# Issuing the gather of the V row ahead of the gather of the U row in each pair

## Chip, cores and metric

One NeuronCore of a Trainium2 chip. The metric is the device time of one execution in microseconds (us), as the median over runs. In what follows TensorE is PE, VectorE DVE, ScalarE ACT, GpSimd POOL and SyncE SP in the rows of the profile; "SPq", "POOLq" and the like are the engines' sequencers where they issue.

## What is computed

One step of a decoder layer over 1024 prompt tokens and 8 x 8 sample tokens: a mixing part (projections, dilated window attention, short convolution) and then a retrieval of experts. The change lies in the second:

```
def peer(x, w_query, sub_keys, expert_u, expert_v):
    ...
        v1, i1 = lax.top_k(s1, PEER_TOPK)
        v2, i2 = lax.top_k(s2, PEER_TOPK)
        ...
        top_s, top_pos = lax.top_k(cand, PEER_TOPK)
        eidx = jnp.take_along_axis(cidx, top_pos, axis=-1)
        gate = jax.nn.softmax(top_s, axis=-1)
        act = jnp.einsum('td,thkd->thk', xb, expert_u[eidx], preferred_element_type=jnp.float32)
        coef = (gate * jax.nn.gelu(act)).astype(xb.dtype)
        return jnp.einsum('thk,thkd->td', coef, expert_v[eidx])
```

For each token and each of 8 heads, 16 experts of 16,384 are chosen (`eidx`). Their rows of `expert_u` (1024 float32 each) are multiplied with the token's row and summed to one number; after gelu and the gate that number is the coefficient of the row of `expert_v` with the same index, and all weighted rows of a token are added up.

## The kernel before

The tokens lie in 9 tiles of 128 rows, one token per partition (the sample tile holds its 64 tokens twice, with half of the experts in each copy). One **job** is one head of one tile: 72 jobs, each with 16 chosen experts per token (8 in the sample tile). For each expert place k of job s there is a **U row**, a tile of 128 x 1024 float32 that holds for each token its own row of `expert_u`, and a **V row** of the same form from `expert_v`. Over all jobs there are 1088 of each kind. A row comes by one indirect DMA that GpSimd issues with 128 indices: `gather_u` (L863) into one of U = 9 buffers `uring`, `gather_v` (L873) into one of V = 8 buffers `vring`.

What is done with them, job by job:

- VectorE chooses the experts of a job (L1960 to L2009), and signals `named` when the indices are written. It does so a job or more ahead.
- VectorE multiplies each U row with the token tile and sums (`dot`, L2033). `u_used` counts these, and frees the buffer.
- After the last dot product of job s, VectorE works out the job's coefficients (`coefs`, L2056 to L2073, with an exponential on ScalarE in between, L1698), and ScalarE makes of each coefficient column a diagonal tile of 128 x 128 (`spread`, L1649).
- While job s+1 has its dot products, the V rows of job s are weighed: TensorE multiplies some with their diagonal tiles and sums in PSUM (`weigh`, L1251), VectorE scales and adds the others (`add_row`, L2049). Up to job 55 VectorE has the odd places k, from job 56 on the places 2, 5, 8, 11 and 14; TensorE has the rest. `v_weighed` and `v_added` free the buffers.

GpSimd's program after its setup is one loop over s. In step s it waits for the names of job s, and then for each k issues the gather of U row k of job s and the gather of V row k of job s-1. `gather_u` waits for the dot product 9 U rows earlier, `gather_v` for the weighing 8 V rows earlier. GpSimd executes in order, so a gather that waits holds all those behind it.

Beside this runs the mixing part of the following tiles as a background: on TensorE, VectorE and ScalarE its pieces are taken in a fixed order, up to a limit that depends on the job and on k (`pace.up_to(limit(s, ...))`), so that it is spread evenly over the jobs until the last segment of tiles is done. Its weights come by DMAs on the queue of SyncE (L711, L715 and others) into three blocks `w`, and its results pass through four PSUM banks `psB`.

Of the kernel before, what the change touches and what calls it, by code (L numbers as in the profile page):

```python
# [249 lines left out]
def width(s):  # L250
    return TOPK // 2 if s // HEADS == PS else TOPK


def rows_before(s):

    return TOPK * s - TOPK // 2 * min(max(s - PS * HEADS, 0), HEADS)
# [184 lines left out]
def peer(nc, io):  # L441
    with ExitStack() as ctx:
# [398 lines left out]
        @block.gpsimd  # L841
        def _(pool):
            pool.memset(eps, EPS).then_inc(eps_set, 1)
            pool.dma_start(mod, io["b_ada"].broadcast_to([NQ, 6 * D])).then_inc(ada_in, 16)
            pool.dma_start(gains[:, 0, :], io["norm1_g"].broadcast_to([NQ, D])).then_inc(ada_in, 16)
            pool.dma_start(gains[:, 1, :], io["norm2_g"].broadcast_to([NQ, D])).then_inc(ada_in, 16)
            pool.wait_ge(mod_done, 1)
            pool.dma_start(io["mod"][:, 0:2 * D], mod[:, 0:2 * D]).then_inc(mod_stored, 16)
            pool.wait_ge(mod_stored, 16)
            pool.dma_start(maskf, io["pmask"]).then_inc(mask_in, 16)  # L850
            pool.wait_ge(ident_in, 16)
            pool.tensor_copy(identb[:], ident[:]).then_inc(mask_set, 1)
            pool.wait_ge(mask_in, 16)
            pool.tensor_copy(mask[:], maskf).then_inc(mask_set, 1)
            pool.wait_ge(mod_done, 2)
            pool.dma_start(io["mod"][:, 2 * D:], mod[:, 2 * D:]).then_inc(mod_stored, 16)
            pool.wait_ge(mod_stored, 32)

            def gather_u(s, k):
                r = rows_before(s) + k  # L860
                if r >= U:
                    pool.wait_ge(u_used, r - U + 1)
                pool.indirect_dma_start(  # L863
                    out=uring[:, r % U, :], out_offset=None, in_=io["expert_u"],
                    in_offset=bass.IndirectOffsetOnAxis(ap=idx[:, s % 4, k:k + 1], axis=0)).then_inc(u_in[r % U], 16)

            def gather_v(s, k):
                r = rows_before(s) + k
                if r - V in on_pe:
                    pool.wait_ge(v_weighed, on_pe[r - V] + 1)  # L870
                if r - V in on_dve:
                    pool.wait_ge(v_added, on_dve[r - V] + 1)
                pool.indirect_dma_start(  # L873
                    out=vring[:, r % V, :], out_offset=None, in_=io["expert_v"],
                    in_offset=bass.IndirectOffsetOnAxis(ap=idx[:, s % 4, k:k + 1], axis=0)).then_inc(v_in[r % V], 16)

            for s in range(JOBS + 1):
                if s < JOBS:
                    pool.wait_ge(named, s + 1)
                for k in range(TOPK):  # L880
                    if s < JOBS and k < width(s):
                        gather_u(s, k)
                    if s and k < width(s - 1):
                        gather_v(s - 1, k)

        @block.tensor
        def _(pe):
# [1302 lines left out]
```

## Time and profile before

| | |
|---|---|
| median of 3 runs | 4041.44 us (4032.77 to 4041.45) |
| profiled execution | 4040.72 us, of which the span 4038.9 us |
| TensorE (PE) busy | 3164.6 us, 78% |
| VectorE (DVE) busy | 2901.7 us, 72% |
| GpSimd (POOL) busy | 2241.4 us, 55% |
| ScalarE (ACT) busy | 665.0 us, 16% |
| DMA packets | 1458.83 MB, mean 361 GB/s |
| of these GpSimd's gathers (queue q0) | 1142.49 MB, 73.3% of 16 engines' span |
| of these the queue of SyncE (q1) | 267.84 MB, 21.3% |

The share of an engine is an average over stages with different limits, so it is read by stretches. Before some 340 us there are no gathers; to about 3200 us the background runs beside them; after that the jobs have the engines almost alone. An indirect DMA stands in two places: as the time that GpSimd takes to issue it, and as the time from issue to landing of its bytes.

### The profile page before, as it was taken

Reading aid. Unit: us, or ns where it says so; the run is one execution under the profiler, and the core shown is the slowest. Engines: PE = TensorE matmul, PEld = TensorE weight load, DVE = VectorE, ACT = ScalarE, POOL = GpSimd, SP = SyncE. Lnnn points to the kernel's source line nnn. Section 1 sums busy time; section 2 is a strip of 40 time slices with the busy share of each in tenths; the row PEclk is TensorE's granted clock in tenths of the full one; section 3 lists DMA queues with packets and bytes.
Section 4 is the critical chain, followed back from the end, with each engine's and each line's share of the span. In section 5 each row is a group of like instructions: output and inputs, shape, how many; then the busy total and the mean of one; then the engine's idle time right before and its main releaser. Section 6 shows DMA issues by size and latency. Waiting matters only on the chain.

```text
span 4038.9 us, 35766 instructions
## 1 busy us (share of the span) xinstructions
PE 3164.6 (78%) x10390; PEld 1806.9 (45%) x10406; DVE 2901.7 (72%) x6586; ACT 665.0 (16%) x1867; POOL 2241.4 (55%) x2189
## 2 busy tenths in 40 slices
PE   5987989889988898889887776669876765566565
PEld 2575757655544455654453443335444431122222
DVE  1115565678798877678779777668677888887897
ACT  0012121221022211221102221111111110010111
POOL 0002333456566755655656566556557677777775
PEclk8988979999998899999997788879988887788988
DMA  6989979999999999999999999999999999999998
GB/s 204 280 252 327 306 267 321 355 389 396 380 381 347 362 376 366 376 397 382 401 378 372 348 356 362 361 357 371 375 365 405 404 406 409 405 401 409 408 373 318
DMA packets 670924, 1458.83 MB, mean 361 GB/s; under 512 B 53745, under 2 KB 378737, under 8 KB 670705
## 3 DMA queue, kind: packets, MB, share of 16 engines
q0 software_dynamic: 313648, 1142.49, 73.3%
q1 hardware_dynamic: 316596, 267.84, 21.3%
q10 hardware_dynamic: 40488, 46.22, 3.3%
q8 instruction: 87, 1.43, 0.1%
q14 instruction: 105, 0.86, 0.1%
HBM read 1422.53 MB, written 33.83 MB: 361 GB/s over the span
## 4 chain that ended last, share of the span: by engine, by line
DMA 15%; PE 9%; POOL 9%; DVE 8%; SPq 5%; issue 5%; ACT 1%; ACTq 0%; POOLq 0%; DVEq 0%
DMA peer_vring<-in_expert_v,peer_idx 9%; POOL peer_uring L863 5%; POOL peer_vring L873 4%; PE peer_psA L1251 4%; SPq L715 3%; DMA peer_uring<-in_expert_u,peer_idx 2%; DVE peer_uring L2033 2%; DMA peer_w<-keys_turned 1%; DVE peer_acc L2049 1%; PE peer_psB L1143 1%; PE peer_psB L1164 1%; DMA peer_w<-in_w_attn_o 1%; DMA peer_w<-in_w_in 1%; PE peer_psB L1036 1%; SPq L198 1%
## 5 line engine op out<-in xcount | busy, mean ns | idle before, releaser
L873 POOL DMA_INDIRECT peer_vring<-in_expert_v,peer_idx x1088 | 1116.2, 1026 | 1071.3 <-PE peer_psA L1251 789.9
L1251 PE MATMUL peer_psA<-peer_vring,peer_diag 128*128 128x512 f32 x2336 | 1291.0, 691 | 478.4 <-DMA peer_vring<-in_expert_v,peer_idx 320.4
L2033 DVE CUSTOM_DVE_ANT_0 peer_uring<-peer_uring,peer_psH 128x1024 f32<-128x1024 f32 x1088 | 1319.0, 1212 | 305.0 <-DMA peer_uring<-in_expert_u,peer_idx 299.8
L863 POOL DMA_INDIRECT peer_uring<-in_expert_u,peer_idx x1088 | 1119.5, 1029 | 503.4 <-issue 296.8
L1251 PEld LDWEIGHTS peer_psA<-peer_vring,peer_diag 128*128 128x128 f32 x2336 | 475.9, 217 | 1113.6 <-issue 938.3
L2049 DVE SCALAR_TENSOR_TENSOR peer_acc<-peer_vring,peer_coef,peer_acc 128x1024 f32<-128x1024 f32 x495 | 636.4, 1286 | 78.0 <-DMA peer_vring<-in_expert_v,peer_idx 72.1
L1220 PE MATMUL peer_psB<-peer_w,peer_hT 128*128 128x256 f32 x1152 | 280.7, 401 | 31.2 <-DMA peer_w<-in_w_query 30.5
L1036 PE MATMUL peer_psB<-peer_w,peer_hT 128*128 128x384 f32 (+1 forms) x864 | 294.5, 496 | 1.3 <-issue 0.7
L1143 PE MATMUL peer_psB<-peer_hT,peer_w 128*128 128x128 f32 (+3 forms) x1152 | 276.7, 399 | 18.4 <-DMA peer_w<-in_w_in 18.4
L1164 PE MATMUL peer_psB<-peer_hT,peer_w 128*128 128x128 f32 (+3 forms) x1024 | 255.4, 405 | 27.5 <-DMA peer_w<-in_w_attn_o 27.5
L1220 PEld LDWEIGHTS peer_psB<-peer_w,peer_hT 128*128 128x128 f32 x1152 | 232.5, 204 | 92.4 <-DMA peer_w<-in_w_query 34.9
L1143 PEld LDWEIGHTS peer_psB<-peer_hT,peer_w 128*128 128x128 f32 x1152 | 200.2, 194 | 101.0 <-issue 20.0
L1164 PEld LDWEIGHTS peer_psB<-peer_hT,peer_w 128*128 128x128 f32 x1024 | 181.6, 197 | 102.4 <-DMA peer_w<-in_w_attn_o 32.1
L1036 PEld LDWEIGHTS peer_psB<-peer_w,peer_hT 128*128 128x128 f32 (+1 forms) x864 | 161.2, 189 | 129.2 <-issue 42.0
L1698 ACT ACTIVATE peer_g<-peer_g 128x16 f32<-128x16 f32 (+1 forms) x72 | 15.5, 215 | 1104.8 <-DVE peer_g L2063 1104.8
L1649 ACT ACTIVATE peer_diag<-peer_ident,peer_coef 128x128 f32<-128x128 f32 x584 | 178.3, 387 | 54.5 <-DVE peer_coef L2073 54.5
L1193 PE MATMUL peer_psB<-peer_w,peer_mT 128*128 128x384 f32 (+3 forms) x432 | 132.1, 463 | 6.2 <-DVE peer_mT L1917 3.7
L1913 DVE TENSOR_TENSOR peer_arena<-peer_arena,peer_psB 128x128 f32<-128x128 f32 (+3 forms) x64 | 27.6, 435 | 143.7 <-PE peer_psB L1164 140.8
L1075 PE MATMUL peer_psB<-peer_w,peer_mT 64*128 64x256 f32 (+3 forms) x272 | 120.5, 527 | 3.0 <-issue 1.1
L1098 PE MATMUL peer_psB<-peer_w,peer_arena 128*128 128x64 f32 x648 | 97.5, 308 | 24.3 <-ACT peer_arena L1511 24.1
L1098 PEld LDWEIGHTS peer_psB<-peer_w,peer_arena 128*128 128x128 f32 x648 | 96.1, 227 | 41.9 <-issue 31.9
L1193 PEld LDWEIGHTS peer_psB<-peer_w,peer_mT 128*128 128x128 f32 (+1 forms) x432 | 81.4, 190 | 60.3 <-issue 19.2
(201 smaller groups left out, 2743.6 us busy)
## 6 DMA issues: line engine op xcount, KB each, us to landing
peer_w<-in_w_in SPq DMA_DIRECT2D x136, 512.0 KB, 10.7
peer_w<-in_w_in SPq DMA_DIRECT2D x24, 1536.0 KB, 15.1
peer_w<-in_w_query SPq DMA_DIRECT2D x32, 1024.0 KB, 17.2
peer_w<-in_w_ada SPq DMA_DIRECT2D x16, 1536.0 KB, 7.9
peer_uring<-in_expert_u,peer_idx POOLq DMA_INDIRECT x1088, 9.7
peer_vring<-in_expert_v,peer_idx POOLq DMA_INDIRECT x1088, 9.6
peer_w<-in_w_conv_o SPq DMA_DIRECT2D x32, 384.0 KB, 12.8
peer_w<-in_w_o SPq DMA_DIRECT2D x8, 1536.0 KB, 8.9
```

The lines of the kernel that those rows point to most:

```text
L863: pool.indirect_dma_start(out=uring[:, r % U, :], out_offset=None, in_=io["expert_u"], in_offset=bass.IndirectOffsetOnAxis(ap=idx[:, s % 4 ...
L873: pool.indirect_dma_start(out=vring[:, r % V, :], out_offset=None, in_=io["expert_v"], in_offset=bass.IndirectOffsetOnAxis(ap=idx[:, s % 4 ...
L1036: last = pe.matmul(dst[0:R, 0:WQKV], hT[:, k, i * P:i * P + R], wv[:, k, :], start=(k == 0), stop=(k == DC - 1))
L1098: last = pe.matmul(bank(key_o)[:, 0:HD], pT[:, t_slot[g, it, b] % 2, (at % 4) * P:(at % 4 + 1) * P], vv[:, kb, col:col + HD], start=(at == ...
L1143: last = pe.matmul(dst[:, 0:m], wv[:, k, part, :], hT[:, k, 0:m], start=(k == 0), stop=(k == DC - 1))
L1164: last = pe.matmul(dst[:, 0:m], wv[:, KC_AT[q] + k, :], src[:, k, 0:m], start=(k == 0), stop=(k == KC[q] - 1))
L1193: last = pe.matmul(dst[0:R, 0:e - a], mT[:, k, i * P:i * P + R], wv[:, k, :], start=(k == 0), stop=(k == DC - 1))
L1220: last = pe.matmul(dst[:, 0:KD], hT[:, k, j * P:(j + 1) * P], wv[:, k, :], start=(k == 0), stop=(k == DC - 1))
L1251: last = pe.matmul(psA[:, c * 512:(c + 1) * 512], diag[:, a % DG, :], vring[:, r % V, c * 512:(c + 1) * 512], start=first, stop=False, ski ...
L1649: act.activation(diag[:, a % DG, :], ident[:], ACT.Copy, scale=coef[:, s % 4, k:k + 1]).then_inc(diag_set, 1)
L2033: dve.tensor_tensor_reduce(uring[:, r % U, :], uring[:, r % U, :], psH[:], 1.0, 0.0, ALU.mult, ALU.add, act_[:, k:k + 1]).then_inc(u_used, 1)
L2049: dve.scalar_tensor_tensor(out=acc[:], in0=vring[:, r % V, :], scalar=c, in1=acc[:], op0=ALU.mult, op1=ALU.add).then_inc(v_added, 1)
```

## The change

In the loop of GpSimd the two calls of a pair change places. The call of `gather_v` now stands first.

```diff
--- before.py
+++ after.py
@@ -878,10 +878,10 @@
                 if s < JOBS:
                     pool.wait_ge(named, s + 1)
                 for k in range(TOPK):
+                    if s and k < width(s - 1):
+                        gather_v(s - 1, k)
                     if s < JOBS and k < width(s):
                         gather_u(s, k)
-                    if s and k < width(s - 1):
-                        gather_v(s - 1, k)
 
         @block.tensor
         def _(pe):
```

No other instruction of any engine is moved; TensorE, VectorE, ScalarE and SyncE have the same rows in the same order.

GpSimd at the end of the first job and the start of the second (L863 is the gather of a U row, L873 that of a V row, L854 and L856 the end of the setup):

```order
 L854 CAST peer_mask<-peer_vring 128x1920
 L856 DMA mod_rows<-peer_uring 9x4096
-L863 DMA peer_uring<-in_expert_u,peer_idx 128x1024 x17
+L863 DMA peer_uring<-in_expert_u,peer_idx 128x1024 x16
+L873 DMA peer_vring<-in_expert_v,peer_idx 128x1024
+L863 DMA peer_uring<-in_expert_u,peer_idx 128x1024
 L873 DMA peer_vring<-in_expert_v,peer_idx 128x1024
 L863 DMA peer_uring<-in_expert_u,peer_idx 128x1024
```

The sixteen U rows of the first job stand as before; then V row 0 of the first job comes ahead of U row 0 of the second, and from there the kinds alternate.

GpSimd at the end of the program:

```order
 L873 DMA peer_vring<-in_expert_v,peer_idx 128x1024
 L863 DMA peer_uring<-in_expert_u,peer_idx 128x1024
-L873 DMA peer_vring<-in_expert_v,peer_idx 128x1024 x9
+L873 DMA peer_vring<-in_expert_v,peer_idx 128x1024 x8
 L442 UNCONDITIONAL_BRANCH
```

The last U row now stands behind the V row of its pair, so that eight V rows, not nine, follow it.

## Rows read from the trace of the kernel before

**Rows 1.** The page, 40 slices: DMA busy tenths, and GB/s moved.

```profile
DMA  6989979999999999999999999999999999999998
GB/s 204 280 252 327 306 267 321 355 389 396 380 381 347 362 376 366 376 397 382 401 378 372 348 356 362 361 357 371 375 365 405 404 406 409 405 401 409 408 373 318
```

**Rows 2.** Stretches: length, busy time of each engine, TensorE clock, DMA share, GB/s.

```profile
1200.00:1600.00 400.00, 353.53 (x1140) 198.13 (x1145) 311.37 (x691) 85.49 (x225) 242.38 (x236) 0.91 1.00 370
2400.00:2800.00 400.00, 284.93 (x944) 155.02 (x943) 286.07 (x612) 70.20 (x218) 228.41 (x220) 0.85 1.03 362
3200.00:3600.00 400.00, 246.12 (x487) 102.07 (x485) 354.73 (x784) 41.59 (x136) 305.73 (x301) 0.79 1.02 404
```

**Rows 3.** Timeline of GpSimd, late part: start, duration, instruction, idle before it.

```profile
3340.23 0.94 POOL L863 DMA_INDIRECT peer_uring<-in_expert_u,peer_idx  x1 [0.30 <-issue]
3341.47 0.94 POOL L873 DMA_INDIRECT peer_vring<-in_expert_v,peer_idx  x1 [0.31 <-issue]
```

**Rows 4.** Waits, whole span: waiter, awaited, total us, times, longest us.

```profile
POOL peer_vring L873 <- PE peer_psA L1251: 789.9, 190, 26.1
PE peer_psA L1251 <- DMA peer_vring<-in_expert_v,peer_idx: 320.4, 141, 7.5
DVE peer_uring L2033 <- DMA peer_uring<-in_expert_u,peer_idx: 299.8, 264, 13.0
PE peer_psA L1251 <- ACT peer_diag L1649: 141.6, 41, 10.0
DVE peer_acc L2049 <- DMA peer_vring<-in_expert_v,peer_idx: 72.1, 127, 3.4
POOL peer_uring L863 <- DVE peer_act L2033: 63.6, 110, 13.1
```

**Rows 5.** Timeline of GpSimd, a hold in the middle part.

```profile
1055.98 1.28 POOL L863 DMA_INDIRECT peer_uring<-in_expert_u,peer_idx  x1 [0.31 <-issue]
1069.79 1.28 POOL L873 DMA_INDIRECT peer_vring<-in_expert_v,peer_idx  x1 [12.53 <-PE peer_psA L1251]
1071.38 0.94 POOL L863 DMA_INDIRECT peer_uring<-in_expert_u,peer_idx  x1 [0.30 <-issue]
```

**Rows 6.** Pieces of the chain: its first, and in at V, out at U.

```profile
1918.53 1.20 DVE peer_acc L2049
...
2352.70 0.94 POOL peer_vring L873
...
2357.09 10.07 DMA peer_uring<-in_expert_u,peer_idx
...
2401.96 0.94 POOL peer_vring L873
...
2406.45 11.24 DMA peer_uring<-in_expert_u,peer_idx
...
2613.96 0.94 POOL peer_vring L873
...
2617.76 12.63 DMA peer_uring<-in_expert_u,peer_idx
...
3128.60 0.98 POOL peer_vring L873
...
3137.47 18.21 DMA peer_uring<-in_expert_u,peer_idx
```

**Rows 7.** Pieces of the chain: in at U, out at V, first and last of eleven.

```profile
3020.86 0.94 POOL peer_uring L863
...
3996.32 1.84 POOL peer_uring L863
...
4000.95 5.98 DMA peer_vring<-in_expert_v,peer_idx
```

**Rows 8.** Gathers from issue to landing, of U (L863) and of V (L873).

```profile
DMA to landing us min/median/max: 4.2/9.7/27.3
...
DMA to landing us min/median/max: 4.1/9.6/27.1
```

## Prediction

> **What bounds the kernel now.** I read the slices of the page first, then a table of stretches, then the waits of the whole span, and last the chain of waits in pieces. The slices [rows 1] show the 16 DMA engines busy at nine tenths in nearly every slice from the seventh on, while the bytes per second go from 318 to 409 GB/s. The stretches [rows 2] say the same in another form: the DMA share is 1.00 to 1.03, and in 3200 to 3600 us GpSimd issues 301 gathers at 404 GB/s. One gather is 128 rows of 4 KB, 524,288 bytes, so at that rate it occupies the DMA engines for 524,288 / 404,000 = **1.30 us**, and a pair (one U, one V) for 2.6 us. The other engine near its limit is TensorE: 353.5 of 400 us busy in 1200 to 1600 us, 246.1 in 3200 to 3600 us.
>
> Where GpSimd itself stands: in the late part it issues without a pause, 0.94 us for a gather and 0.30 us between two [rows 3], which is 1.24 us and a little less than the 1.30 us that the bytes need. So there the transfers set the pace. In the earlier part it is held up, and always in front of a V gather: the waits [rows 4] put 789.9 us (190 times) on V rows that TensorE has not yet weighed, because a ring of 8 V rows is full. In front of U gathers it waited 63.6 us for the dot products, 110 times, mostly the 0.30 us that lie between any two issues, so the ring of 9 U rows is hardly ever what stops it. [Rows 5] show such a hold: a V gather waits 12.53 us, and the U gather behind it comes 1.59 us later.
>
> **The change part by part.** Nothing is added or taken away: 1088 U and 1088 V gathers stay. Since the two kinds alternate through all jobs, swapping them in each pair leaves U, V, U, V, ... as it was. Only the partners shift: in front of V row k of the job before there now stands U row k-1 and no longer U row k. The order of the other engines' instructions and of the queue of SyncE is the same. I cost each place where the shift can be felt.
>
> Start: V row 0 of the first job goes before U row 0 of the second. Both stood behind the same wait for the job's indices before, so neither is held by a new wait; I take 0, and at most one gather, 1.3 us, either way.
>
> End: the last U row is issued one gather later, behind one V row, and the 8 V rows after it stay. The last coefficients can come at most 1.3 us later, and V rows then land while they are worked out. I take 0, at most 1.3 us more.
>
> Late part (from about 3200 us): the stream of gathers is bound by bytes. Each U row lands one gather later and each V row one gather sooner, once; a phase, not a rate. The consumers wait for either kind already [rows 4]: TensorE 320.4 us for V rows, VectorE 299.8 us for U rows and 72.1 us for V rows. I take 0. The cover is the steady DMA queue; if GpSimd began to wait in front of a V row for more than the queue holds, each such time would cost the part not covered.
>
> Middle part (from about 700 to 3200 us): here GpSimd stands in front of a full V ring, and what it has issued beyond that point counts. Before, U row k was already under way when V row k had to wait; now U row k goes out right behind it and lands where U row k+1 landed, one pair or 2.6 us later in the stream. This costs time only where the chain of waits enters the stream of gathers at a released V row and leaves it at a U row. In the pieces of the chain, which go back to 1918.5 us, I count four such crossings [rows 6], at 2352.70, 2401.96, 2613.96 and 3128.60 us. Each becomes longer by two gathers: 4 x 2.6 = **10.4 us**. Crossings that enter and leave at a V row have the same number of gathers in between as before and cost 0. The opposite crossing, in at a U row and out at a V row, gets shorter by two gathers; there are eleven, from 3020.86 to 3996.32 us [rows 7], so at most 11 x 2.6 = 28.6 us of gain. I take 0 of it, because nearly all of these U gathers come 0.30 us after the instruction before them, the least gap there is [rows 3]: they were not really held, and the stream is bound by bytes. For the stretch before 1918.5 us the chain shows nothing; the nearest row is that TensorE is busy for 353.5 of 400 us there [rows 2], so a U row that comes later is mostly hidden behind its matrix products. I take 0, at most another 10.4 us.
>
> How late a row lands is measured: 4.2 us from issue at the least, 9.7 us in the median for U and 9.6 us for V [rows 8], and 10.1 to 18.2 us in the four crossings [rows 6]. So some 9.7 / 1.30 = 7 gathers or their like are ahead of a new one in the queue, and the order of issue decides when a row lands. The Trainium skill (DMA: Bandwidth & Descriptors, "Anatomy of one DMA — SWDGE (gpsimd) path") fits one such transfer as about 2.0 us and its bytes at 436 GB/s. Worked out from that page's figures, an estimate, a gather would land 3.2 us after its issue, and with 9 U rows in the ring one place more or less would then cost nothing, a time of 4040.7 us. The trace does not agree: its median is three times that, since the page's figure is for a transfer with no others ahead of it, so I keep the 10.4 us.
>
> Sum: the profiled execution took 4040.7 us (span 4038.9 us and 1.8 us around it), 0.7 us under the median of the three runs shown, 4041.4 us, which lie between 4032.8 and 4041.5 us. 4040.7 + 10.4 = 4051.1 us, rounded to **4051 us**, 0.24% over the median. About 0.3%, 12 us, is what a measurement of this kernel can tell from no change, so this is "no change that can be measured", with a lean to slower.
>
> **The rivals.**
>
> *Slower, through the coefficients.* The place is the end of each job. The last dot product of a job needs the last U row; the coefficients follow, ScalarE makes the diagonal tiles, TensorE weighs the first V row, and that sets free the ring slot for V row 8. TensorE waits for these tiles 41 times, 141.6 us [rows 4]. It decides wherever the last U row lands only when VectorE asks for it; then each of these 41 waits grows by one gather (1.3 us) to one pair (2.6 us): 53 to 107 us, so 4094 to 4147 us. For it speaks that VectorE waits for U rows 264 times [rows 4]. Against it: where TensorE is busy with its projections the tiles are ready in time, and where bytes are the limit a hold is made up from the queue.
>
> *Faster, V rows sooner.* If the eleven opposite crossings are real holds, their 28.6 us come back, and with the 10.4 us still paid the time is 4040.7 - 28.6 + 10.4 = 4022 us, or 4012 us if the four crossings vanish as well. For it speaks that V is what both GpSimd (789.9 us) and TensorE (320.4 us) wait for [rows 4]. Against it: a V gather held by its full ring is released by TensorE at the same moment in either order.
>
> *Nothing at all.* The change may not do what it says: seen from the stream, only one place at the start and one at the end differ, and with a saturated queue the shift is a phase. Then 4040.7 us; it falls into "no change" as the forecast does.
>
> **How the numbers follow.** No change is 0.46: 0.32 for the forecast and 0.14 for "nothing at all". Slower through the coefficients or through more crossings before 1918.5 us than I took (4051.1 + 10.4 = 4061.5 us and up): 0.39. Faster: 0.15. The likeliest case alone reaches from 4033 to 4054 us. To hold the time 8 times in 10 the range takes in the faster rival's middle, 4022 us, and the slower one's lower half, to 4105 us; what is left out is the upper half of the slower rival (about 0.12) and the far end of the faster (about 0.07).
>
> **What would show it.** Right: the waits of VectorE for U rows grow above 299.8 us, those of VectorE's sums for V rows fall below 72.1 us, GpSimd's wait in front of V rows stays within some tens of us of 789.9 us, the DMA share in the three stretches stays 1.00 or above, and the late part has its 300 gathers in 400 us. The slower rival shows as TensorE's wait for the diagonal tiles well above 141.6 us, with GpSimd's wait for V rows up by as much. The faster one shows as a clearly smaller wait of TensorE for V rows than 320.4 us, with the middle part shorter. I am wrong if the time changes by over 12 us while these waits stay as they are.

## The result, and the profile after

| | before | after |
|---|---|---|
| median | 4041.44 us (4032.77 to 4041.45, 3 runs) | 4084.96 us (4081.59 to 4089.74, 3 runs) |
| ratio to before | | 1.0119, 95% interval 1.0100 to 1.0138 |
| profiled execution | 4040.72 us, span 4038.9 us | 4089.74 us, span 4087.9 us |

The change makes the kernel 1.2% slower by the ratio (40 to 56 us, by its interval); the two medians lie 44 us apart. That lies in the stated range and beyond the 4051 us that were forecast; the forecast of "no change" was wrong, the lean was right.

Where the time went can be read from the coefficients, which close each job (L2073 of VectorE, one per job). The rows are from the timeline of VectorE: job 8, job 24, job 47 and the last job, 71. Before:

```profile
982.37 0.18 DVE L2073 TENSOR_TENSOR peer_coef<-peer_g,peer_gates 128x16 f32<-128x16 f32 x1
...
1869.17 0.17 DVE L2073 TENSOR_TENSOR peer_coef<-peer_g,peer_gates 128x16 f32<-128x16 f32 x1
...
3140.95 0.17 DVE L2073 TENSOR_TENSOR peer_coef<-peer_g,peer_gates 128x16 f32<-128x16 f32 x1
...
4011.22 0.17 DVE L2073 TENSOR_TENSOR peer_coef<-peer_g,peer_gates 128x8 f32<-128x8 f32 x1
```

and after:

```profile
986.90 0.17 DVE L2073 TENSOR_TENSOR peer_coef<-peer_g,peer_gates 128x16 f32<-128x16 f32 x1
...
1890.09 0.17 DVE L2073 TENSOR_TENSOR peer_coef<-peer_g,peer_gates 128x16 f32<-128x16 f32 x1
...
3184.67 0.17 DVE L2073 TENSOR_TENSOR peer_coef<-peer_g,peer_gates 128x16 f32<-128x16 f32 x1
...
4061.43 0.17 DVE L2073 TENSOR_TENSOR peer_coef<-peer_g,peer_gates 128x8 f32<-128x8 f32 x1
```

The kernel is 4.5 us behind at job 8, 20.9 us at job 24, 43.7 us at job 47 and 50.2 us at the last coefficients; the spans differ by 49.0 us. So 39.2 of these 50.2 us are lost in the middle part, 6.5 us from job 47 to job 71, and 4.5 us before job 8. This is one trace against one: a few us at a single job are no result.

The middle part as one stretch, from job 7 to job 47, by the table of stretches (columns as in [rows 2]), before and after:

```profile
930.00:3142.00 2212.00, 1802.56 (x5894) 1029.14 (x5909) 1708.98 (x3789) 410.90 (x1152) 1336.05 (x1288) 0.89 1.01 374
```

```profile
930.00:3185.00 2255.00, 1821.51 (x5912) 1034.28 (x5910) 1705.05 (x3793) 411.04 (x1150) 1340.74 (x1289) 0.88 1.00 367
```

VectorE and GpSimd have the same work: VectorE is busy for 1709 and 1705 us, GpSimd for 1336 and 1341. TensorE is busy for 1803 and 1822 us, at a granted clock of 0.89 and 0.88 in the mean. The stretch is 43 us longer, and the bytes per second go from 374 to 367 GB/s while the DMA share hardly moves, 1.01 to 1.00.

The waits of the whole span after the change, against [rows 4]:

```profile
POOL peer_vring L873 <- PE peer_psA L1251: 817.1, 190, 26.3
DVE peer_uring L2033 <- DMA peer_uring<-in_expert_u,peer_idx: 486.8, 388, 14.0
...
PE peer_psA L1251 <- DMA peer_vring<-in_expert_v,peer_idx: 255.9, 117, 8.6
...
PE peer_psA L1251 <- ACT peer_diag L1649: 212.7, 46, 12.4
...
DVE peer_acc L2049 <- DMA peer_vring<-in_expert_v,peer_idx: 4.4, 3, 3.2
```

VectorE waits for U rows 486.8 us where it was 299.8, 388 times where it was 264. Its sums no longer wait for V rows: 4.4 us, where it was 72.1. Both together: 491.2 against 371.9 us, 119 us more. GpSimd's wait in front of V rows is nearly what it was (817.1 and 789.9 us). The hold of [rows 5] is there too, after the change (timeline of GpSimd):

```profile
1067.56 1.27 POOL L863 DMA_INDIRECT peer_uring<-in_expert_u,peer_idx  x1 [0.30 <-issue]
1081.41 1.27 POOL L873 DMA_INDIRECT peer_vring<-in_expert_v,peer_idx  x1 [12.59 <-PE peer_psA L1251]
1082.99 0.94 POOL L863 DMA_INDIRECT peer_uring<-in_expert_u,peer_idx  x1 [0.30 <-issue]
```

It looks the same, 12.59 us where it was 12.53. But the U gather at 1067.56 us is that of U row 9, and row 10 goes out at 1082.99; before, row 10 was the one at 1055.98, ahead of the hold.

The chain of waits after the change, as the page sums it up:

```profile
DMA peer_uring<-in_expert_u,peer_idx 7%; POOL peer_vring L873 5%; POOL peer_uring L863 5%; PE peer_psA L1251 4%; DMA peer_vring<-in_expert_v,peer_idx 2%; DVE peer_uring L2033 2%; SPq L711 2%; SPq L715 2%; DVE peer_acc L2049 2%; PE peer_psB L1164 1%; DMA peer_w<-in_w_attn_o 1%; DMA peer_w<-in_w_in 1%; DMA peer_w<-keys_turned 1%; PE peer_psB L1143 1%; PE peer_psB L1036 1%
```

The page of the kernel before has 9% for the landing of V rows and 2% for that of U rows; now U has 7% and V 2%. In the chain's pieces, which go back to 1937.9 us after the change, the crossings that enter at a V gather and leave at a U row are 15, where they were 4 [rows 6]. The first and the last of them:

```profile
2099.79 0.95 POOL peer_vring L873
...
4050.68 0.94 POOL peer_vring L873
...
4051.93 6.30 DMA peer_uring<-in_expert_u,peer_idx
```

### The profile page after: what moved, and what is told of

Its sections match the earlier page's. It is cut to its first block, busy times and chain, and to the rows that moved or that the text cites. A ratio compares the mean times of both kernels' runs of the same rounds, so it can differ in the third digit from the quotient of the medians.

```text
span 4087.9 us, 35781 instructions
## 1 busy us (share of the span) xinstructions
PE 3181.3 (78%) x10406; PEld 1813.7 (44%) x10406; DVE 2891.7 (71%) x6586; ACT 666.1 (16%) x1867; POOL 2253.9 (55%) x2189
## 4 chain that ended last, share of the span: by engine, by line
DMA 14%; POOL 10%; PE 9%; DVE 8%; issue 6%; SPq 5%; ACT 1%; ACTq 0%; DVEq 0%; POOLq 0%
DMA peer_uring<-in_expert_u,peer_idx 7%; POOL peer_vring L873 5%; POOL peer_uring L863 5%; PE peer_psA L1251 4%; DMA peer_vring<-in_expert_v,peer_idx 2%; DVE peer_uring L2033 2%; SPq L711 2%; SPq L715 2%; DVE peer_acc L2049 2%; PE peer_psB L1164 1%; DMA peer_w<-in_w_attn_o 1%; DMA peer_w<-in_w_in 1%; DMA peer_w<-keys_turned 1%; PE peer_psB L1143 1%; PE peer_psB L1036 1%
## 5 line engine op out<-in xcount | busy, mean ns | idle before, releaser
L873 POOL DMA_INDIRECT peer_vring<-in_expert_v,peer_idx x1088 | 1120.0, 1029 | 1104.6 <-PE peer_psA L1251 817.1
L1251 PE MATMUL peer_psA<-peer_vring,peer_diag 128*128 128x512 f32 x2336 | 1301.3, 697 | 495.3 <-DMA peer_vring<-in_expert_v,peer_idx 255.9
L2033 DVE CUSTOM_DVE_ANT_0 peer_uring<-peer_uring,peer_psH 128x1024 f32<-128x1024 f32 x1088 | 1322.1, 1215 | 493.5 <-DMA peer_uring<-in_expert_u,peer_idx 486.8
L863 POOL DMA_INDIRECT peer_uring<-in_expert_u,peer_idx x1088 | 1128.2, 1037 | 503.1 <-issue 307.8
L1251 PEld LDWEIGHTS peer_psA<-peer_vring,peer_diag 128*128 128x128 f32 x2336 | 481.6, 219 | 1134.2 <-issue 882.1
L2049 DVE SCALAR_TENSOR_TENSOR peer_acc<-peer_vring,peer_coef,peer_acc 128x1024 f32<-128x1024 f32 x495 | 635.9, 1285 | 4.5 <-DMA peer_vring<-in_expert_v,peer_idx 4.4
L1649 ACT ACTIVATE peer_diag<-peer_ident,peer_coef 128x128 f32<-128x128 f32 x584 | 178.6, 390 | 54.7 <-DVE peer_coef L2073 54.7
L1111 PE MATMUL peer_psB<-peer_ident,peer_arena 128*128 128x128 f32 x324 | 64.6, 337 | 60.8 <-ACT peer_arena L1492 57.7
```

What stands on the lines that cost most here:

```text
L863: pool.indirect_dma_start(out=uring[:, r % U, :], out_offset=None, in_=io["expert_u"], in_offset=bass.IndirectOffsetOnAxis(ap=idx[:, s % 4 ...
L873: pool.indirect_dma_start(out=vring[:, r % V, :], out_offset=None, in_=io["expert_v"], in_offset=bass.IndirectOffsetOnAxis(ap=idx[:, s % 4 ...
L1251: last = pe.matmul(psA[:, c * 512:(c + 1) * 512], diag[:, a % DG, :], vring[:, r % V, c * 512:(c + 1) * 512], start=first, stop=False, ski ...
L1649: act.activation(diag[:, a % DG, :], ident[:], ACT.Copy, scale=coef[:, s % 4, k:k + 1]).then_inc(diag_set, 1)
L2033: dve.tensor_tensor_reduce(uring[:, r % U, :], uring[:, r % U, :], psH[:], 1.0, 0.0, ALU.mult, ALU.add, act_[:, k:k + 1]).then_inc(u_used, 1)
L2049: dve.scalar_tensor_tensor(out=acc[:], in0=vring[:, r % V, :], scalar=c, in1=acc[:], op0=ALU.mult, op1=ALU.add).then_inc(v_added, 1)
```

## The experiments

The theories are named by letters in what was expected. The **lead** of the U rows is the number of them that are out beyond the V row whose weighing GpSimd awaits in front of the full V ring: 8 before the change, 7 after it. **A**: the loss comes through the last U rows of a job (last dot product, coefficients, diagonal tiles, first weighing). **B**: every dot product comes later in the middle part; in the form **B1**: what counts is how many U rows are out when GpSimd is held in front of a full V ring. **C**: a V row ahead of a U row costs something in every pair, in all stages. **D**: VectorE asks for the rows of a pair in the other order than they land. All ratios are to runs of the kernel before on the same chip, with 95% intervals, and the microseconds beside a ratio are its share of some 4040 us. Runs whose edit adds three lines show L2036 for L2033, L2052 for L2049 and L1254 and L1652 for L1251 and L1649; the run with the U stream further ahead shows 13 lines more.

### Which stage, and which pairs

The edit, here with the condition of the first run:

```diff
                 for k in range(TOPK):
+                    v_first = s < 48
+                    if v_first and s and k < width(s - 1):
+                        gather_v(s - 1, k)
                     if s < JOBS and k < width(s):
                         gather_u(s, k)
-                    if s and k < width(s - 1):
+                    if not v_first and s and k < width(s - 1):
                         gather_v(s - 1, k)
```

> V row first in jobs 0 to 47 only, U row first from job 48 on. Where the loss was found in the middle part (theories A and B: U rows that come a pair later while GpSimd is held in front of a full V ring): the whole loss, +38 to +46 us over the kernel before. Theory C (a V row ahead of a U row costs a little in every pair, wherever it stands): 752 of 1088 pairs, so +30 us.

Measured: 4074.08 us, ratio 1.0094 (1.0075 to 1.0114), +38 us. At the low end of A and B; C's 30 us (1.0075) is at the very edge.

```diff
+                    v_first = s >= 48
```

> V row first from job 48 on only. Theories A and B: 0 to +6 us, since there the bytes set the pace and GpSimd is not held. Theory C: 336 of 1088 pairs, +13 us.

Measured: 4039.81 us, ratio 1.0006 (0.9993 to 1.0019). In the late part the order costs nothing that can be measured; C, with 13 us, is out.

```diff
+                    v_first = k >= 14
```

> V row first only in the last two pairs of each job (k = 14 and 15), in all jobs. Theory A (the loss comes through the job's last U rows: last dot product, coefficients, diagonal tiles, first weighing): most of the loss, +25 to +45 us. Theory B (every dot product comes later and with it VectorE's share of the background; the last rows are not special): 2 of 16 of it, +5 us. Theory C: +5 us.

Measured: 4045.42 us, ratio 1.0013 (0.9998 to 1.0028), +5 us.

```diff
+                    v_first = k < 14
```

> V row first in the pairs k = 0 to 13, U row first in the last two of each job. Theory A: little, 0 to +12 us, since the last U rows go out as before. Theories B and C: 14 of 16 of the loss, +38 us.

Measured: 4077.32 us, ratio 1.0102 (1.0083 to 1.0120), +41 us. With the run before it this is the end of theory A: the end of the job is as before the change, and nearly the whole loss is there. The waits say it once more. TensorE's wait for the diagonal tiles and VectorE's wait for U rows, first of the run with k = 14 and 15, then of that with k = 0 to 13:

```profile
DVE peer_uring L2036 <- DMA peer_uring<-in_expert_u,peer_idx: 345.6, 286, 13.6
...
PE peer_psA L1254 <- ACT peer_diag L1652: 214.7, 45, 12.6
```

```profile
DVE peer_uring L2036 <- DMA peer_uring<-in_expert_u,peer_idx: 454.3, 379, 8.0
...
PE peer_psA L1254 <- ACT peer_diag L1652: 124.5, 32, 10.0
```

214.7 us of wait for the tiles go with a loss of 0.1%, 124.5 us with one of 1.0%. That wait was 141.6 us before the change and 212.7 us after; by itself it is no sign of the loss.

```diff
+                    v_first = 8 <= k < 14
```

> V row first only in the pairs k = 8 to 13. In these, before the change, lies the long hold of the middle part (V row 10 behind TensorE's first piece of background; some two thirds of all time held). Theory B1: most of the loss, +25 to +43 us. If every pair counts alike: 6 of 16, +16 us.

Measured: 4053.48 us, ratio 1.0036 (1.0022 to 1.0050), +14 us. What B1 was made to expect here is wrong: the pairs around the long hold have no more than their share.

```diff
+                    v_first = k < 8
```

> V row first only in the pairs k = 0 to 7. If every pair counts alike, as the runs with k = 8 to 13 and k = 14 to 15 say: 8 of 16, +20 to +26 us, so that the three parts add up to the whole. If only the pairs around the long hold count: under +10 us.

Measured: 4057.34 us, ratio 1.0046 (1.0028 to 1.0064), +19 us. The three parts of a job, 8, 6 and 2 of 16 pairs, cost 0.46, 0.36 and 0.13%, together 0.95%, where the change cost 1.19% (1.00 to 1.38). Every place k counts about alike, so the loss is not tied to the place of the long hold.

### Lead or order: moving a buffer, and VectorE's own order

The loop of the change, with one buffer moved from the U ring to the V ring (only the line of the rings is shown):

```diff
-        U, V, K2 = 9, 8, 2 * KEYS
+        U, V, K2 = 8, 9, 2 * KEYS
```

> V row first everywhere, as in the change, but one buffer is moved from the U ring to the V ring (8 and 9). Theory B1 (what counts is how many U rows are out when GpSimd is held in front of a full V ring): V row j+9 is now held behind the weighing of row j, and U rows up to j+8 are out by then, as many as in the kernel before; so the loss is gone, 0 to +12 us over before. Theory D (with the V row directly ahead, VectorE's dot product waits for both transfers of a pair, at every place): the loss stays, +35 to +50 us.

Measured: 4043.15 us, ratio 1.0004 (0.9991 to 1.0018). The loss is gone though every V gather is still ahead of its U gather. This is what B1 says and D does not. But VectorE's waits are not those of the kernel before:

```profile
DVE peer_uring L2036 <- DMA peer_uring<-in_expert_u,peer_idx: 381.0, 325, 14.6
DVE peer_acc L2052 <- DMA peer_vring<-in_expert_v,peer_idx: 3.9, 3, 2.6
```

It still waits 81 us longer for U rows than before the change; only the sum with V rows, 384.9 us, is near the 371.9 us of the kernel before.

The same rings with the loop of the kernel before:

> The order of the kernel before, with rings of 8 U and 9 V rows. Theory B1: U rows up to j+9 are out when V row j+9 is held, one more than before; VectorE's waits for U rows in the middle part fall, and the time by 5 to 40 us, unless the shorter U ring takes it back (then GpSimd's wait for dot products grows from 63.6 us). Theory D: no change, within 8 us.

Measured: 4033.25 us, ratio 0.9986 (0.9973 to 0.9999). This is 0.14% faster than the kernel before, with an interval that just excludes no change: 6 us, the low end of what B1 expects and within the 8 us of D, so this run does not decide between them. VectorE's wait for U rows falls and GpSimd's wait for dot products grows, both as expected:

```profile
DVE peer_uring L2033 <- DMA peer_uring<-in_expert_u,peer_idx: 245.2, 237, 4.1
...
POOL peer_uring L863 <- DVE peer_act L2033: 138.4, 133, 12.9
```

The rings as before, and each U gather one pair ahead of where it was (only the new loop is shown; `us` is the list of all U rows in order, `next_u` issues the next of them, behind the wait for its job's indices, and `done` counts them):

```diff
+            for s, k in order:
+                if s < JOBS and k < width(s):
+                    target = us.index((s, k)) + 1 + (LEAD if s else 0)
+                    while done < min(target, len(us)):
+                        next_u()
+                if s and k < width(s - 1):
+                    gather_v(s - 1, k)
```

> Rings of 9 and 8 as before; the U stream is moved one pair further ahead, so that in front of V row k of the job before there stands U row k+1. Theory B1: as many U rows out at a hold as in the run with rings 8 and 9, so 5 to 40 us faster than before, if the U ring of 9 does not stop GpSimd (its wait for dot products then grows from 63.6 us). Theory D: no change, within 8 us.

Measured, with LEAD = 1: 4044.69 us, ratio 1.0011 (0.9996 to 1.0025). A miss for B1: no gain, which is what D expects here; D falls by the first run of this part and by the next one. VectorE's largest wait is now for the other kind of row:

```profile
DVE peer_acc L2062 <- DMA peer_vring<-in_expert_v,peer_idx: 407.5, 234, 9.6
```

For U rows it waits 1.6 us in all. With rings of fixed size, lead that is given to U is taken from V.

VectorE takes the V row first, too, on top of the change:

```diff
+                    if s and k < width(s - 1) and on_vector(s - 1, k):
+                        add_row(s - 1, k)
                     if s < JOBS and k < width(s):
                         dot(s, k)
-                    if s and k < width(s - 1) and on_vector(s - 1, k):
-                        add_row(s - 1, k)
```

> V row first as in the change, and VectorE too takes the V row first: the sum of V row k of the job before stands ahead of the dot product of U row k. Theory D (the loss is that VectorE asks for the rows of a pair in the other order than they land): the loss is gone or halved, +0 to +22 us over the kernel before. Theory B1 (the U rows have lost lead on the held V rows, whatever VectorE takes first): +30 to +50 us.

Measured: 4078.37 us, ratio 1.0092 (1.0072 to 1.0112), +37 us. D falls: the order in which VectorE asks hardly matters.

Last, the change and the kernel before, each with a U ring of 8 and the V ring of 8:

> The change with a U ring of 8 in place of 9, V ring 8. Theory B1: at a hold in front of V row k only U rows up to k-1 are out, so the ninth U buffer is idle there, and the time is that of the change within 12 us, +36 to +55 us over the kernel before. If the U ring is what limits (rival): clearly above that, over +60 us.

Measured: 4078.13 us, ratio 1.0096 (1.0077 to 1.0116), +39 us.

> The order of the kernel before with a U ring of 8 in place of 9, V ring 8. Theory B1: the order gives the lead, not the ninth buffer; 0 to +12 us over before. If the lead that the change lost is that one buffer (rival): the loss of the change, +35 to +50 us.

Measured: 4040.32 us, ratio 1.0002 (0.9990 to 1.0014). The ninth U buffer is worth nothing that can be measured in either order. From these rings of 8 and 8, one more V buffer alone takes V first from 1.0096 to 1.0004, and U first from 1.0002 to 0.9986. So it is the place of the U row against the V ring that decides: with a lead of 7 the kernel loses (1.0119, 1.0096), with 8 it does not (1, 1.0002, 1.0004), and with 9 little or nothing is won (0.9986, and 1.0011 where the lead was taken from V).

### All runs on one line each

VectorE's waits for gathered rows, U and V together, from the profiled execution of each run, beside the ratio of the times:

| run | waits, us | more than before, us | ratio |
|---|---|---|---|
| U first, rings 8 and 9 | 315.6 | -56 | 0.9986 |
| V first from job 48 | 366.9 | -5 | 1.0006 |
| U first, rings 8 and 8 | 369.0 | -3 | 1.0002 |
| before | 371.9 | 0 | 1 |
| V first, rings 8 and 9 | 384.9 | 13 | 1.0004 |
| V first, k = 14, 15 | 403.8 | 32 | 1.0013 |
| U one pair further ahead | 409.1 | 37 | 1.0011 |
| V first, k = 0 to 7 | 430.0 | 58 | 1.0046 |
| V first, k = 8 to 13 | 430.9 | 59 | 1.0036 |
| V first, k = 0 to 13 | 466.5 | 95 | 1.0102 |
| V first, sums first | 473.5 | 102 | 1.0092 |
| V first, rings 8 and 8 | 484.7 | 113 | 1.0096 |
| V first to job 47 | 485.1 | 113 | 1.0094 |
| V first (the change) | 491.2 | 119 | 1.0119 |

The time goes with this sum, roughly: up to some 37 us more are nearly hidden, and the change's 119 us stand beside 44 us of time. It is a reading made afterwards, and each sum is of one execution; that the waits cause the loss it does not show.

## Why the prediction was partly wrong

- **Late part: "a phase, not a rate", "I take 0".** Right. V first from job 48 on cost 0.06%, with no change well inside the interval. In the change's own profile the time lost from job 47 to the last coefficients is 6.5 us, and 5.3 us to the end of the span.
- **"Before, U row k was already under way when V row k had to wait; now U row k goes out right behind it."** Right as far as the place of the U row goes: one more buffer in the V ring gives the lead back, and the loss is gone with V still ahead. That the loss comes through the long holds themselves is not shown: the pairs k = 8 to 13 around the longest of them cost 0.36%, their share and no more.
- **"Four such crossings", "4 x 2.6 = 10.4 us", and 0 before 1918.5 us.** These two terms failed, together by a factor of four. Up to job 24, whose coefficients come at 1869.17 us before, 20.9 us were lost, where the prediction took 0 and at most 10.4; from there to job 47 another 22.8 us, where it took 10.4. The step that failed is to take the number of crossings from the chain of the kernel before. The chain is one path, and it begins at 1918.5 us; the chain of the kernel after has 15 crossings of that kind, and the landing of U rows has 7% of the span where it had 2%. The likely reading is that other paths ran beside the old chain, on which a U row landed just before it was needed, and that these came to the front; no run shows them one by one. The last four of the 15, from 3313.96 us on, lie in the late part, where the order costs nothing, so their number is no price either. Before 1918.5 us "a U row that comes later is mostly hidden behind its matrix products" rested on TensorE's busy time alone; VectorE's waits for U rows up to there go from 68.2 to 144.3 us.
- **A second count, in [rows 4], would have missed on the other side.** VectorE waited for U rows 264 times. One gather more for each is 264 x 1.3 = 343 us, one pair 686 us, where 44 us were lost. After the change there are 388 such waits and 187 us more of them: more waits (124) rather than longer ones, 1.14 us in the mean before and 1.25 us after. The sums' waits for V rows fall by 68 us, which leaves the 119 us of the table.
- **"A hold is made up from the queue", "the stream is bound by bytes".** Said of the places where bytes are the limit, and right for the late part (1.0006). The middle part looks alike by its DMA share and is not: there the share stood at 1.01 and 1.00 while the same bytes took 43 us longer, 374 against 367 GB/s. A full DMA share did not mean that the bytes set the pace.
- **The slower rival** named nearly the right time (4094 to 4147 us) by the wrong mechanism. One half of its sign came true, 212.7 us of wait for the diagonal tiles, 71 us more; the other, as much more of GpSimd's wait for V rows, did not (27 us). Late U rows at the end of the job alone cost 0.13%, and the run with nearly the whole loss had less of that wait than the kernel before. The range reached to 4105 us for this rival's lower half, so that the time lies in the range is in part luck: the forecast's own mechanism was given 4033 to 4054 us. What the prediction named beside this rival, more crossings before 1918.5 us than it took (4061.5 us and up), fits the 20.9 us lost up to job 24.
- **The signs.** Three of the five signs of being right came true (VectorE's waits for U rows 486.8 us, its sums' for V rows 4.4 us, GpSimd's in front of V rows 817.1 us); the DMA share in 1200 to 1600 us was 0.99, and the late part had 295 gathers in 400 us where it had 301. The waits showed the way in which the change works, not its size.
- **The faster rival** did not come: TensorE waited less for V rows (255.9 us against 320.4 us), and the time grew. Whether the opposite crossings were real holds no run tested.
- **The landing time.** The U rows' median from issue to landing is 9.7 us before [rows 8] and 9.2 us after. By the fit of the Trainium skill (DMA: Bandwidth & Descriptors, "Anatomy of one DMA — SWDGE (gpsimd) path") a gather would land 3.2 us after its issue, an estimate. The traces do not agree with that, nor does the measured 4085 us with the 4040.7 us that the prediction drew from it. The skill's fit is per DMA, and its section does not say what transfers ahead in a queue add; that these make the landing longer is the prediction's reading.

What stays open is how VectorE's waits become time. TensorE's wait for the diagonal tiles is not the way; that the background's pieces on VectorE come late and hold TensorE's banks was only argued, and no run took them apart. Open too is the part of TensorE's clock. The mean granted clock over a kernel's runs is 0.871 with the change and 0.873 to 0.876 in the other kernels that lose 0.36% or more, and 0.877 to 0.882 in the rest; in the middle stretch TensorE is busy 19 us longer (in 18 more recorded instructions). Whether the lower clock is a cause of the loss or comes from TensorE's waiting, no run separates. No run has more than 17 buffers in the two rings together.

## What to carry to other kernels

Where two streams of loads share one in-order issuing engine and one of them has the ring that fills, the place of the other stream at that point is its lead: issue the one that does not block first, and give a spare buffer to the ring that blocks. The price of a load that comes later could not be read from the kernel before: the crossings of the one chain that ended last gave 10.4 us, the waits that existed already 343 us or more, and 44 us were measured. What decided were runs with the load later in some pairs or some jobs alone, and with one buffer moved. That the DMA engines are fully busy by their share is no proof that they set the pace; look at their bytes per second too, and at what they move.

## What was not expected

The DMA engines' busy share does not tell how much they move: 1.05 at 400 GB/s and 1.01 at 266 GB/s can be seen around one hold of the kernel before, in the table of stretches (columns as in [rows 2]):

```profile
1040.00:1043.00 3.00, 2.20 (x7) 0.95 (x5) 0.63 (x2) 0.00 (x0) 2.39 (x3) 1.00 1.05 400
...
1070.00:1073.00 3.00, 3.00 (x11) 1.81 (x10) 2.93 (x8) 0.00 (x0) 2.39 (x3) 1.00 1.01 266
```

The second stretch comes just after the hold of [rows 5], when the gathers in flight had run out. By the DMA view of these two stretches, the first is gathers for 94.0% of the engines' time (302 packets, 1.11 MB), the second SyncE's queue for 100.2% (1568 packets, 0.79 MB): some 3.7 KB a packet against 0.5 KB. So a share of 1 goes with fewer bytes where the packets are small. And the ninth U buffer, 4 KB in each partition, made no difference in either order (1.0002 and, against the change's 1.0119, 1.0096), while the same 4 KB in the V ring took back all of the change's loss.
